# Last 64 tokens of an expert layer on gathered rows, the other 192 dense, first table in plain fp32

**Profiler page.** One profiled execution on the slowest core, in us unless ns is written; L12 is line 12 of the kernel. 1 busy time (PEld: TensorE's weight loads), 2 busy tenths in 40 slices (PEclk: granted clock), 3 DMA queues, 4 the chain that ended last, 5 costly groups with the idle time before them and its releaser, 6 DMA issues.

```text
span 3593.7 us, 71500 instructions
## 1 busy us (share of the span) xinstructions
PE 3541.8 (99%) x21668; PEld 3167.0 (88%) x21668; DVE 2191.9 (61%) x3512; ACT 1785.1 (50%) x3065; POOL 1885.4 (52%) x1357
## 2 busy tenths in 40 slices
PE   8999999999999999999999999999999999999999
PEld 6889998999888888888879999888888888888889
DVE  6779765656888885336646597555556433333355
ACT  1154464645444444556445556455555555555554
POOL 0037675555444444444145491888885555555534
PEclk9999999999999999999999999999999999999999
DMA  5454554665677755664435555888787776777755
GB/s 177 141 164 147 159 162 134 183 202 181 221 234 234 234 193 186 192 193 145 139 116 191 164 186 180 190 188 188 187 187 210 229 216 216 216 216 216 221 180 167
DMA packets 388760, 672.45 MB, mean 187 GB/s; under 512 B 75968, under 2 KB 76096, under 8 KB 386080
## 3 DMA queue, kind: packets, MB, share of 16 engines
q1 hardware_dynamic: 344304, 630.46, 56.2%
q0 software_dynamic: 44336, 40.39, 5.7%
HBM read 649.58 MB, written 21.10 MB: 187 GB/s over the span
## 4 chain that ended last, share of the span: by engine, by line
PE 80%; DVE 10%; issue 5%; DVEq 1%; ACT 1%; POOL 1%; DMA 0%; SPq 0%; ACTq 0%; POOLq 0%
PE ps L714 10%; PE ps L798 9%; PE ps L799 9%; PE ps L802 9%; PE ps L700 8%; PE ps L693 8%; PE ps L697 8%; PE ps L718 5%; PE ps L660 4%; DVE arena L1377 3%; DVE wlo L497 2%; DVE ps L1795 2%; DVE arena L1374 1%; DVE ps L1371 1%; PE ps L1126 1%
## 5 line engine op out<-in xcount | busy, mean ns | idle before, releaser
L484 ACT ACTIVATE whi<-ring 128x512 fp32r<-128x512 f32 x2208 | 1371.0, 631 | 1279.0 <-PE ps L802 437.1
L497 POOL TENSOR_TENSOR wlo<-ring,whi 128x512 fp32r<-128x512 f32 x714 | 950.0, 1332 | 1035.8 <-ACT whi L484 1035.0
L497 DVE TENSOR_TENSOR wlo<-ring,whi 128x512 fp32r<-128x512 f32 x702 | 602.2, 869 | 776.8 <-ACT whi L484 752.3
L714 PE MATMUL ps<-xhl,whi 128*128 128x512 f32 x2880 | 786.3, 394 | 0.0
L714 PEld LDWEIGHTS ps<-xhl,whi 128*128 128x128 f32 x2880 | 492.2, 189 | 66.1
L798 PE MATMUL ps<-whi,xhl 128*128 128x512 f32 x1360 | 529.0, 389 | 0.0
L799 PE MATMUL ps<-whi,xhl 128*128 128x512 f32 x1360 | 529.0, 389 | 0.0
L2944 POOL DMA_INDIRECT gates<-arena x256 | 422.4, 1650 | 150.3 <-issue 78.3
L718 PEld LDWEIGHTS ps<-xhl,wlo 128*128 128x128 f32 x2880 | 441.8, 189 | 63.6 <-DVE wlo L497 2.5
L718 PE MATMUL ps<-xhl,wlo 128*128 128x256 f32 x2880 | 458.3, 281 | 1.6 <-DVE wlo L497 1.6
L802 PE MATMUL ps<-wlo,xhl 128*128 128x512 f32 x1360 | 418.6, 389 | 0.0
(11 more groups left out here) (261 smaller groups left out, 3744.4 us busy)
## 6 DMA issues: line engine op xcount, KB each, us to landing
ring<-stream SPq DMA_DIRECT2D x2380, 256.0 KB, 3.6
gates<-arena POOLq DMA_DIRECT2D x16, 1024.0 KB, 5.2
arena<-gates POOLq DMA_DIRECT2D x32, 512.0 KB, 6.2
gates<-arena POOLq DMA_INDIRECT x256
res<-xT SPq DMA_DIRECT2D x4, 512.0 KB, 8.0
res<-xT POOLq DMA_DIRECT2D x1, 2048.0 KB, 11.1
outT<-res POOLq DMA_DIRECT2D x1, 2048.0 KB, 9.8
parked<-outT POOLq DMA_DIRECT2D x1, 2048.0 KB, 10.4
```

What stands on the lines that cost most here:

```text
L484: act.activation(quarters(whi, g), quarters(ring[:, n % SLOTS, :], g), ACT.Copy).then_inc(w_hi, 1)
L497: eng.tensor_tensor(quarters(wlo, g), quarters(ring[:, n % SLOTS, :], g), quarters(whi, g).bitcast(F32), ALU.subtract).then_inc(done, 1)
L714: pe.matmul(ps[:, p % 4, :], block(whi, k), xhl[:, :, k * T:(k + 1) * T], start=(k == 0), stop=False, skip_group_check=True)
```

**Old kernel.**

- time, median of 3 runs: 3596.76 us (3595.84 to 3599.39)
- span of the profiled execution: 3593.7 us
- PE, PEld busy: 99%, 88%
- DVE, ACT, POOL busy: 61%, 50%, 52%
- DMA: 672.45 MB, mean 187 GB/s
- chain that ended last: PE 80%, DVE 10%, issue 5%

**Computes.**

```python
PEER_HEADS, PEER_NKEYS, PEER_TOPK = 8, 128, 16   # 16384 experts
    ...
    eidx = e1 * PEER_NKEYS + e2
    gates = jax.nn.softmax(vs, axis=-1).astype(xn.dtype)
    ...
    def block(args):
        xb, ib, gb = args
        act = jax.nn.gelu(jnp.einsum('tkd,td->tk', expert_u[ib], xb))
        return jnp.einsum('tk,tkd->td', act * gb, expert_v[ib])
```

**Change tried.** The dense part covers tokens 0 to 191 (`TD`). The first table's panels are no longer split: each takes 16 plain fp32 matmuls of 192 columns, straight from the ring. In the second table a tile of 192 tokens is 128 high, 64 high beside 64 of their rests, and 128 rests, so five matmuls of 512 columns stand in place of six for each quarter. For tokens 192 to 255, whose 128 chosen experts lie as two halves over the 128 partitions, GpSimd gathers rows of both tables, 64 gathers of 128 rows of 8 KB for each table; VectorE multiplies and reduces them against the token vectors, and later accumulates them with their weights. A gather of the first table is issued after every third scatter. The scatters are 192 instead of 256. In the first table the ring is refilled once TensorE has used a quarter.

```diff
 TILES = {name: KD * k for k, name in enumerate(("ffn", "mix2", "ffn2", "ple"))}
 
 
@@ -236,7 +242,7 @@
...
+                if split == 2:
+                    for q in range(4):
+                        if q < 3:
+                            sp.wait_ge(quarter_used, turn(i, 6, 3 * quarter_index(n - 2) + q + 1))
+                        else:
+                            sp.wait_ge(panel_done, turn(i, 2, n - 1))
+                        fill(n, q, i)
...
+            def project_plain(j, i=None):
+
+                n, p = PANELS["eu"] + j, OUT["eu"] + j
+                pe.wait_ge(evac_done, turn(i, 4, p - 3))
+                for q in range(4):
+                    wait_landed(pe, n, q, i, 4)
+                    if j == 0:
+                        pe.wait_ge(rms_out, RO[6] + q + 1)
+                    for k in range(4 * q, 4 * q + 4):
+                        mm = pe.matmul(ps[:, p % 4, 0:TD], slot(n, k), nxe[:, k * T:k * T + TD], start=(k == 0), stop=(k == KD - 1))
+                    mm.then_inc(quarter_used if q < 3 else panel_done, 1)
...
+            def accumulate_experts(n):
+
+
+                def one(k, i=None, first=False, end=False):
+                    pe.wait_ge(tile_lo, turn(i, 8, FT + 2 * k + 2))
+                    if first:
+                        pe.wait_ge(S["route_copied"], 12)
+                    parts = first_ev if first else pair_tile[k % 2]
+                    hi, both, lo = parts[:, 0:P], parts[:, P:2 * P], parts[:, 2 * P:3 * P]
+                    for g in range(4):
+                        upper_ready(n + k, g, i, 4)
+                        if first:
+
+                            pe.wait_ge(evac_done, next(p for p in range(OUT["pg"] - 4, OUT["pg"]) if p % 4 == g) + 1)
+                        w = slice(g * BANK, (g + 1) * BANK)
+                        pe.matmul(ps[:, g, :], hi, whi[:, w], start=first, stop=False)
+                        pe.matmul(ps[:, g, :], lo, whi[:, w], start=False, stop=False)
+                        pe.matmul(ps[:, 4 + g, :], both, whi[:, w], start=first, stop=False)
+                        quarter_ready(n + k, g, i, 4)
+                        pe.matmul(ps[:, g, :], hi, wlo[:, w], start=False, stop=end)
+                        mm = pe.matmul(ps[:, 4 + g, :], both, wlo[:, w], start=False, stop=end)
+                        mm.then_inc(quarter_used if g < 3 else panel_done, 1)
...
+                            mm = pe.transpose(bank[:, at + b * P:at + (b + 1) * P], rows[:, b * D + m * P:b * D + (m + 1) * P], ident)
+                        if own is not None:
+
+                            pe.matmul(bank[:, at + P:at + TD], rows[:, D + m * P:D + (m + 1) * P], halves, start=True, stop=True,
+                                      skip_group_check=True)
+                            mm = pe.matmul(bank[:, at + TD:at + T], own[:, m * P:(m + 1) * P], halves, start=True, stop=True,
+                                           skip_group_check=True)
...
-            split_loop(PANELS["eu"], OUT["eu"], NARROW, "eu")
-            with pe.Fori(0, (NK - NARROW) // 4) as i:
-                for j in range(NARROW, NARROW + 4):
-                    project_wide(PANELS["eu"] + j, OUT["eu"] + j, i)
-            accumulate_all(PANELS["ev"], NK, FT, OUT["pg"], first_ev, lambda: None)
-            turn_sums(1, rows2)
-
-
-            pe.wait_ge(pos_p_in, 32)
+            project_plain(0)
+            project_plain(1)
+            pe.wait_ge(S["route_copied"], 8)
+            for k in range(KD):
+                for half in range(2):
+                    mm = pe.matmul(ps[half * TG:(half + 1) * TG, 4 + k // 4, k % 4 * P:(k % 4 + 1) * P], nxe[:, k * T + TD:(k + 1) * T],
+                                   ident, start=True, stop=True, skip_group_check=True)
+                if k % 4 == 3:
+                    mm.then_inc(S["route_pe"], 1)
+            for j in (2, 3):
+                project_plain(j)
+            with pe.Fori(0, NK // 4 - 1) as i:
+                for j in range(4, 8):
+                    project_plain(j, i)
+            accumulate_experts(PANELS["ev"])
+            pe.wait_ge(S["own_step"], 3 * STEPS + 2)
+            turn_sums(1, rows2, xtm)
...
-            for j in range(DIGITS):
-                for g in range(4):
-                    rest_one(dve, PANELS["eu"] + OWN + 1 + j, g)
-                    digit_part(4 * j + g)
-            dve.wait_ge(res_parked, 16)
-            at = cdf[0]
-            L(stt(at, etm[:, 0:T], float(NK), etm[:, T:2 * T], ALU.mult, ALU.add))
-            L(ts(at, at, float(T), con[:, CC["lane"]:CC["lane"] + 1], ALU.mult, ALU.add))
+            for k in range(48):
+                digit_part(k)
...
+            for k in range(STEPS):
+                rows = u_rows[k % 4]
+                dve.wait_ge(row_in[k % 4], row_before[k % 4] + 16 * (k // 4 + 1))
+                tell("own_step", dve.tensor_tensor_reduce(rows, rows, xtm, 1.0, 0.0, ALU.mult, ALU.add, own_act[:, k:k + 1]))
...
+            def expert_tile(k, i=None):
+
+                dve.wait_ge(tile_hi, turn(i, 8, FT + k + 1))
+                parts = pair_tile[k % 2] if k else first_ev
+                for a, n, to in ((0, P, 2 * P), (P, TG, TD)):
+                    c = A[:, k * TD + a:k * TD + a + n] if i is None else A[:, bass.ds(i * (8 * TD) + (k * TD + a), n)]
+                    tile_c.mark(tt(parts[:, to:to + n], c, parts[:, a:a + n].bitcast(F32), ALU.subtract))
+
+            def own_value_half(t, i=None):
+
+                dve.wait_ge(row_in[t // 2 % 4], turn(i, 16, row_before[t // 2 % 4] + 16 * (t // 8 + STEPS // 4 + 1)))
+                dve.wait_ge(S["own_step"], turn(i, 8, STEPS + t + 1))
+                w = own_value[:, t // 2:t // 2 + 1] if i is None else own_value[:, bass.ds(i * 4 + t // 2, 1)]
+                part = slice(t % 2 * 1024, (t % 2 + 1) * 1024)
+                N["own_step"].mark(stt(sums[t % 2], v_rows[t // 2 % 4][:, part], w, sums[t % 2], ALU.mult, ALU.add))
...
             with dve.Fori(0, NK // 8 - 1) as i:
-                tile_c.enter(i, 8)
+                tile_c.enter(i, 16)
                 N["gated"].enter(i, 8)
+                N["own_step"].enter(i, 8)
                 for k in range(1, 9):
                     gate(k + 1, i)
-                    tile_rest(k, A, FT, i, 8)
-                    rests(dve, PANELS["ev"] + k, i, 8)
+                    expert_tile(k, i)
+                    value_rest(k, 1, i)
+                    own_value_half(k - 1, i)
+                    value_rest(k, 3, i)
...
+            def expert(j, i=None):
+
+                act.wait_ge(panel_done, turn(i, 4, PANELS["eu"] + j + 1))
+                c = A[:, j * TD:(j + 1) * TD] if i is None else A[:, bass.ds(i * (4 * TD) + j * TD, TD)]
+                evac.link(fn(c, ps[:, j % 4, 0:TD], ACT.Gelu_apprx_tanh))
...
+            act.wait_ge(S["own_step"], STEPS)
+            tell("route_act", fn(own_act, own_act, ACT.Gelu_apprx_tanh))
+
+            def expert_tile(k, i=None):
+
+                act.wait_ge(panel_done, turn(i, 4, PANELS["ev"] + k - 1))
+                act.wait_ge(S["gated"], turn(i, 4, k + 1))
+                c = A[:, k * TD:(k + 1) * TD] if i is None else A[:, bass.ds(i * (4 * TD) + k * TD, TD)]
+                fn(pair_tile[k % 2][:, 0:TD], c, ACT.Copy).then_inc(tile_hi, 1)
+
             evac.base, evac.k = OUT["pg"], 0
-            accumulation_high(PANELS["ev"], NK, A, FT, S["gated"])
+            turns = (NK - 1) // 4
+            with act.Fori(0, turns) as i:
+                for k in range(1, 5):
+                    expert_tile(k, i)
+                    high_parts(act, PANELS["ev"] + k, i, 4)
...
-            rests(pool, PANELS["eu"])
-            pool.wait_ge(w_lo_dve, 2 * split_index(PANELS["eu"] + 1))
-            rests_alone(PANELS["eu"] + 1, OWN)
+
+            def gather_u(k):
+
+                if k >= 4:
+                    pool.wait_ge(S["own_step"], k - 3)
+                pool.indirect_dma_start(u_rows[k % 4], None, expert_rows, bass.IndirectOffsetOnAxis(ap=row_u[:, k:k + 1], axis=0)) \
+                    .then_inc(row_in[k % 4], 16)
+
+            def gather_v(k):
+
+                if k >= 4:
+                    pool.wait_ge(S["own_step"], STEPS + 2 * (k - 3) + 2)
+                pool.indirect_dma_start(v_rows[k % 4], None, stream_rows, bass.IndirectOffsetOnAxis(ap=row_v[:, k:k + 1], axis=0)) \
+                    .then_inc(row_in[k % 4], 16)
 
             pool.wait_ge(S["pk_et"], 1)
+            sent = 0
             for h in range(PH):
-                for b in range(2):
+                for b, count in enumerate((TOPK, HALF_K)):
                     if h:
 
-                        pool.wait_ge(scattered[b], 16 * TOPK * h)
-                    for k in range(TOPK):
-                        c = b * P + h * TOPK + k
+                        pool.wait_ge(scattered[b], 16 * count * h)
+                    for k in range(count):
+                        c = b * P + h * count + k
```

(157 more changed lines are left out.)

149 lines of the change are left out of this document (62 added, 87 removed).

**Effect.** Run time went down by 1.4%.

The kernel takes 3545.07 us (median of 4 runs, 3542.67 to 3552.28), against 3596.94 before: the ratio is 0.986, with a 95% interval of 0.9846 to 0.9874. The spans of the two profiled executions are 3593.7 and 3543.2 us, 50.5 us apart. One execution of a variant further down (all rests on VectorE) ran at a granted clock of 0.277 and took 11804 us; it is left out of that variant's median.

What follows compares the result with a forecast made beforehand. The prediction took DMA to bound both tables once gathers began, eating nearly all of TensorE's gain of about 145 us: 35 us lost in the first table, 50 won in the second, giving 3580 us, range 3500 to 3650.

Steps and rivals of the forecast that it cites:

- two terms: First table: ends near 2800 us instead of 2772, 35 us lost with the turn; second table: about 650 instead of 700, 50 won.
- TensorE's prices: Both tables: 332 ns a 192-column matmul, 5.3 us a first-table panel; 4.52 us a second-table panel; about 145 us gained on TensorE alone.
- 38 less 8: First table, TensorE alone: 38 us less over 128 panels, less some 8 us for turning the 64 tokens.
- the load of the first table: First table, behind the routing near 2235 us: DMA time of 95 panels, 64 gathers and 192 scatters, 331 + 175 + 65 = 571 us.
- the prediction's prices: DMA engine time: 3.5 us a panel, 2.6 to 2.9 a gathered megabyte, about 0.34 a scatter.
- The second step that failed: Second table: DMA sets 5.1 us a panel, above TensorE's 4.52; 128 panels take about 650 us instead of 700.
- 3.5, 1.4 and 0.27: Second table, DMA time a panel in us: 3.5 for the panel's stream, the others for gathers and gate rows, given as 5.1 together.

**Why the prediction was wrong.**

The forecast was 3580 us, 16 us faster, and the kernel became 52 us faster, at 3545. The direction was right and the size was not, as two terms were wrong in opposite directions: the first table, which was to lose 35 us, won 51, and the second, which was to win 50, won 3. That 3580 us came within 35 us of the measured time is luck, as most of the 86 us of the one error stood against the 47 of the other.

**What caused the measured outcome.** The first expert table. Between the two profiled executions lie 50.5 us; the first table won 51.1 and all other stages together lost 0.6. A panel costs TensorE 16 plain fp32 matmuls of 192 columns at 324 ns, 5.19 us, where the split form at 256 columns cost 5.60 in its main part. TensorE was the limit before and still is: it is busy without a gap in this table in both kernels. With the same plain matmuls at 256 columns a panel took 6.88 us and the kernel 3758.0 us, so it is the 64 tokens less that pay; the plain form alone loses. A split form at 192 columns was not tried; if its cost falls with the columns it takes 5.60 x 192/256 = 4.2 us a panel of TensorE's time, an estimate. That the second table could start so soon also needed GpSimd's scatters and gathers to end in time, which they just did (below). The second table, which was to give all of the gain, gave 3 us.

**TensorE's prices were near.** The prediction estimated 332 ns a matmul of 192 columns and 5.3 us a panel. Measured were 324 and 5.19, a gain of 51 us where 38 less 8 had been counted. For the second table it put 4.52 us of TensorE's work; with VectorE's accumulation cut to 16 of its 1024 columns, a stretch of it ran at 4.59.

**The step that failed first: the load of the first table.** The prediction took the DMA engines for the limit of the first table. It added the DMA time of the stream, the gathers and the scatters to 571 us behind the routing, let the table end near 2800 us, and counted 35 us lost there. It ended at 2721. With 60 of the 64 gathers of the first table left out, the table took 671.7 us instead of 669.3 and the kernel 3541.9 us: the load did not hold TensorE up inside the table. The sum had three faults. The sizes were taken from stretches with other traffic: the stream moved 90.46 MB in 60.1% of 450 us, 334 GB/s and not 302, so a panel costs 3.1 us of the engines and not 3.5. And the shares of the two queues were treated as parts of one whole; they added up to 104% here, so the scatters' share, 0.13 MB in 18.6% of 450 us in the kernel before, reads as time that their packets were under way, and not as room taken from the stream. At the prediction's prices what was moved in those 450 us, 90.46 MB of stream, 55 gathers and 167 scatters, would have taken some 507 us. (Of these prices, 0.34 us a scatter is 0.32 by the figures that it was taken from.) Last, the scatters and gathers began at 2192.6 us and not near 2235.

The load did bear on the turn to the second table, by a path that the prediction did not have. GpSimd issues its 192 scatters and 64 gathers one behind the other; the last gather had landed at 2717.6 us, 525 us after the first scatter, and the second table's first tile waits for it. TensorE paused 3.3 us there, and not at all with 60 gathers left out. Begun at 2235, the same 525 us would have ended some 42 us later, when the table had long been done. That is an estimate; by it most of the first table's gain would have been lost without the early start.

**The second step that failed: the second table.** The prediction put 5.1 us a panel, set by DMA, against TensorE's 4.52, and counted 50 us won. Its own terms, 3.5, 1.4 and 0.27, add up to 5.17, which is 662 us for 128 panels and 34 us won, so 16 of the 50, as much as the whole forecast gain, came from rounding. Measured were 5.36 us, and 3 us won in all. The size of a panel is near, but 128 panels multiply the 0.26 us to 33, the start of the table takes some 8 more, and the cause is another. With the second table's gathers left out, at 220 GB/s, a panel still took 5.3 us. What sets it is that VectorE and GpSimd take turns: VectorE's two-input operations can stand still while a tensor operation of GpSimd runs, an accumulation for 1.05 us beside one of 1.30. With all four subtractions that make a panel's rest (`wlo`) on VectorE, and none on GpSimd, VectorE had more to do and was busy less, a panel fell to 4.9 us, and the kernel to 3480.5 us. The prediction had priced neither engine's work in this table; before, VectorE was busy 39% and GpSimd 52% of the time there.

The Trainium skill, page SBUF — State Buffer, section Who interferes with whom, states this as a rule: an instruction of VectorE with two inputs in SBUF contends with one of GpSimd that reads SBUF, and the order of issue decides which of the two blocks. The trace agrees that they contend, with 0.34 against 1.85 us for one and the same product. The order alone does not account for it: a product that began 0.03 us behind an operation of GpSimd took its 0.34 us, and GpSimd's operation 1.53 instead of 1.30. Nor is a panel a plain sum of both: 2.6 us of GpSimd's two operations beside about 3.2 of VectorE's would be 5.8, and 5.36 were measured, so part of the time overlaps. (The 3.2 are an estimate: with all four subtractions on VectorE a panel took 4.42 us where VectorE ran without a pause, 3000.23 to 3004.65, less two of 0.6.)

DMA looks like the next limit, not far away. With VectorE's accumulation cut to 16 columns the second table moved 355 GB/s over 500 us, share 0.98, at 4.67 us a panel; with all four subtractions on VectorE it moved 340, share 0.95, and ScalarE waited 149.6 of the 500 us for the ring. No run with fewer bytes tested this. The Trainium skill, page DMA: Bandwidth & Descriptors, section Specifications, gives about 358 GB/s as one core's limit from HBM. Three stretches of 100 us with the accumulation cut ran at 360 to 362 GB/s, slightly above it, so that figure was not a ceiling here.

What stays open: the start of the second table. Its 693.6 us are some 8 more than 128 panels of 5.36, and a reload of 2 MB, gathers and gate loads fall together there. With the second table's gathers left out it took 679.8 us, no more than 128 panels at that run's 5.3 us, so the gathers have a part in it; what the reload and the gate loads add was not tried.

**What to carry to other kernels.**

Where a single engine is busy without a gap, price its work, and test every other load by whether that engine waits. The shares of DMA queues are not parts of one whole: here they reached 104% together, and the engine did not wait. Follow also what the next stage waits for at the turn: here a chain of 256 issues on GpSimd ended together with the first table.

Before work is moved to an idle engine, look at who else runs beside it: a VectorE operation with two SBUF operands beside GpSimd's tensor operations can take several times as long, here 1.85 instead of 0.34 us. When the mean of a simple operation is more than its shortest, list its durations against the other engine's timeline.

A busy share of 97% may be waiting: here two more operations a panel made the same engine less busy and the kernel faster.

**What the runs showed of the hardware.**

- VectorE's 128x192 product took 0.34 or 1.85 us and its 128x1024 accumulation 1.27 or 2.32 us, the longer ones where a tensor operation of GpSimd fell in. An indirect issue of GpSimd does not do it: beside one of 2.01 us the product took 0.35 us.
- Plain fp32 matmuls cost 324 ns at 192 columns and 430 at 256 at a granted clock of 1.00, two records each: in proportion to the columns.
- The two DMA queues' shares reached 104% together at 332 GB/s, and the stream's own rate over its share was 302 GB/s in the second table before, and 334 beside gathers of 8 KB rows in the first table after.
